# The second norm's output made feature-major by transposing DMAs instead of TensorE

**Profile.** One profiled execution on the slowest core, in us unless ns is written; L12 is line 12 of the kernel. 1 busy time (PEld: TensorE's weight loads), 2 busy tenths in 40 slices (PEclk: granted clock), 3 DMA queues, 4 the chain that ended last, 5 costly groups with the idle time before them and its releaser, 6 DMA issues.

```text
span 2203.1 us, 33998 instructions; the slowest of 8 cores (2195.6 to 2203.1 us)
## 1 busy us (share of the span) xinstructions
PE 2136.4 (97%) x12718; PEld 1207.3 (55%) x12816; DVE 921.5 (42%) x1688; ACT 835.5 (38%) x1688; POOL 106.0 (5%) x204
## 2 busy tenths in 40 slices
PE   5799999999999999999999999999999999999998
PEld 3346566556556656564445555555555555444443
DVE  4555533553354336432444545454545453000023
ACT  3653431452155225512445555555555553000010
POOL 1000010001000100010000000000000001001000
PEclk9899999999999999999999999999999999999999
DMA  9746381528343743475334434343433335937288
GB/s 159 187 128 144 100 147 30 134 78 150 51 125 79 129 81 114 85 125 126 149 138 105 77 58 77 58 77 60 75 61 74 65 71 96 186 82 134 50 227 296
DMA packets 82653, 241.79 MB, mean 110 GB/s; under 512 B 7598, under 2 KB 45610, under 8 KB 68650
## 3 DMA queue, kind: packets, MB, share of 16 engines
q0 software_dynamic: 28800, 133.95, 35.7%
q1 hardware_dynamic: 51100, 96.22, 13.6%
q10 hardware_dynamic: 2592, 9.44, 1.1%
HBM read 327.63 MB, written 46.35 MB: 170 GB/s over the span
## 4 chain that ended last, share of the span: by engine, by line
PE 91%; DMA 4%; ACT 2%; issue 1%; DVE 1%; POOL 0%; DVEq 0%; ACTq 0%; SPq 0%; POOLq 0%
PE ps L675 31%; PE ps L610 17%; PE ps L691 15%; PE ps L653 6%; PE ps L482 6%; PE ps L473 5%; PE ps L491 3%; DMA arena<-xall 2%; DMA arena<-xs 2%; PE ps L456 1%; PE ps L624 1%; PE ps L501 1%; PE ps L511 1%; PE ps L589 1%; PE ps L595 1%
## 5 line engine op out<-in xcount | busy, mean ns | idle before, releaser
L675 PE MATMUL ps<-arena 128*128 128x384 bf16 (+1 forms) x4224 | 689.7, 326 | 2.5 <-DVE arena L1153 2.5
L675 PEld LDWEIGHTS ps<-arena 128*128 128x128 bf16 x4224 | 409.7, 97 | 282.0 <-issue 4.9
L610 PE MATMUL ps<-arena 128*128 128x384 bf16 (+1 forms) x2304 | 380.1, 326 | 0.0
L691 PE MATMUL ps<-arena 128*128 128x512 bf16 x1552 | 340.4, 379 | 2.1 <-DVE arena L1241 0.4
L610 PEld LDWEIGHTS ps<-arena 128*128 128x128 bf16 x2304 | 224.5, 98 | 147.1
L691 PEld LDWEIGHTS ps<-arena 128*128 128x128 bf16 x1584 | 155.0, 98 | 187.4 <-issue 0.8
L1195 DVE SCALAR_TENSOR_TENSOR arena<-arena 128x1184 f32<-128x1184 f32 x88 | 127.7, 1451 | 263.0 <-ACT arena L911 260.2
L838 ACT ACTIVATE arena<-ps 128x386 f32<-128x386 f32 x144 | 69.9, 491 | 273.1 <-PE ps L610 234.2
L482 PE MATMUL ps<-arena 128*128 128x512 bf16 x640 | 149.2, 379 | 0.0
L653 PE MATMUL ps<-arena 128*128 128x512 bf16 (+1 forms) x626 | 138.2, 379 | 1.7 <-DVE arena L1139 0.8
L473 PE MATMUL ps<-arena 128*128 128x512 bf16 x601 | 136.2, 379 | 2.2
(11 more groups left out here) (145 smaller groups left out, 2027.8 us busy)
## 6 DMA issues: line engine op xcount, KB each, us to landing
arena<-wup POOLq DMA_DIRECT2D x44, 1024.0 KB, 7.9
arena<-wg POOLq DMA_DIRECT2D x48, 512.0 KB, 11.6
arena<-wdn POOLq DMA_DIRECT2D x44, 512.0 KB, 8.9
arena<-xall SPq DMA_DIRECT2D x17, 1024.0 KB, 7.5
arena<-sr SPq DMA_DIRECT2D x64, 256.0 KB, 3.5
nr_s<-arena SPq DMA_DIRECT2D x64, 256.0 KB, 2.2
x1d<-arena SPq DMA_DIRECT2D x9, 1024.0 KB, 4.1
arena<-x1d SPq DMA_DIRECT2D x9, 1024.0 KB, 11.8
```

Of the source, the lines that this page charges most:

```text
L610: ins = e.matmul(ps[:, bank * 512:bank * 512 + c1 - c0], lhsT=G[i % 6][:, kc, :], rhs=hT[:, kc, 126 + c0:126 + c1], start=(kc == 0), stop= ...
L675: ins = e.matmul(ps[:, bank * 512:bank * 512 + c1 - c0], lhsT=wb[:, kc, hf * 128:(hf + 1) * 128], rhs=h2T[:, kc, c0:c1], start=(kc == 0), ...
L691: ins = e.matmul(PSf(bank), lhsT=actT[:, kc, 128 * t:128 * t + 128], rhs=DS[down_slot(pc)][:, kc % 4, :], start=(kc == 0), stop=(kc == NJ ...
```

**Timings so far.**

| | before |
|---|---|
| time, median of 3 runs | 2208.35 us (2207.57 to 2209.82) |
| profiled execution: time / span of the slowest core | 2204.61 / 2203.1 us |
| spans of the 8 cores | 2195.6 to 2203.1 us |
| TensorE matmuls busy | 2136.4 us (97%) |
| VectorE / ScalarE busy | 921.5 (42%) / 835.5 us (38%) |
| TensorE's share of the chain that ended last | 91% |
| output projection, first matmul to last | 1013.1 to 1158.3 us |

**Task.**

```python
m = sigmoid(g_a) * a + sigmoid(g_r) * r             # pooling and retention branches, merged
x1 = x + rmsnorm(m @ w_out, g_post_mix)
h2 = rmsnorm(x1, g_pre_ffn)                         # x1 / rms(x1) * g_pre_ffn
up = h2 @ w_up                                      # 2048 -> 11264
c = causal_dwconv(up_ext, conv_w, conv_b)           # 3 taps, needs the 2 tokens before
f = (gelu(c[..., D_FF:]) * c[..., :D_FF]) @ w_down
y = x1 + rmsnorm(f, g_post_ffn)
```

**Change tried.** TensorE's transposes of the nine 128-token tiles and VectorE's evictions go. VectorE takes over the last scaling from ScalarE and multiplies the norm weight in at the same time; the weight comes broadcast to all partitions by one more load (`GF`, 8 KB a partition). SyncE then issues one transposing DMA a tile from `bb` to `h2T`. The context tile is still transposed by TensorE, behind the projection of tile 2. The three `UP` weights wait for the last of these DMAs as well as for the end of the projection. `h2T` is put 28 bytes further, with rows of 1168 columns.

```diff
-UNITS = [(0, 0), (0, 1), (1, 0), (1, 1), (2, 0), "h2", (2, 1), (0, 2), (1, 2), (2, 2)]
+UNITS = [(0, 0), (0, 1), (1, 0), (1, 1), (2, 0), (2, 1), (0, 2), (1, 2), (2, 2)]
...
-        h2T = V("hT", 36928, BF16, "p (k n) -> p k n", k=16)
+        h2T = V("hT", 37376, BF16, "p (k n) -> p k n", k=16)[:, :, 14:1168]
...
# TensorE
-                if t > 0:
-                    transpose_h2(t - 1)
+                if t == 2:
+                    transpose_ctx()
...
-                w.wait_ge(v_h2, (3, 6, 9)[c])
+                w.wait_ge(v_h2, "ctx")
+                for t in range(3 * c + 1, 3 * c + 4):
+                    w.wait_ge(d_h2[t], "all")
...
# ScalarE
-                if t >= 2:
-                    w.wait_ge(p_h2, t - 2)
+                if t == 2:
+                    w.wait_ge(p_h2, "ctx")
+                if t > 2:
+                    w.wait_ge(d_h2[t - 2], "all")
...
-                w.wait_ge(v_b, ("rs2", t))
-                w.wait_own(a_b)
-                e.activation(out=bb[t % 2][0:nr, :], in_=bx[t % 2][0:nr, :], func=AF.Copy,
-                             scale=stat[0:nr, 43 + 4 * t:44 + 4 * t]).then_inc(a_b.h, a_b.up(("xb", t)))
...
# VectorE
-                if t > 0:
-                    evict_h2(t - 1)
+                if t == 2:
+                    evict_ctx()
...
+                w.wait_ge(d_gf, "all")
+                e.scalar_tensor_tensor(out=bb[t % 2][0:nr, :], in0=bx[t % 2][0:nr, :], scalar=stat[0:nr, c + 3:c + 4],
+                                       in1=GF[0:nr, :], op0=ALU.mult, op1=ALU.mult).then_inc(
+                    v_b.h, v_b.up(("xb", t)))
...
# GpSimd, load_up
                 if j < 5:
                     w.wait_ge(p_out, 9)
+                    w.wait_ge(d_h2[9], "all")
...
# SyncE
             load_bx(1)
+            e.dma_start(out=GF, in_=gvec[2].partition_broadcast(128)).then_inc(d_gf.h, d_gf.up("all", 16))
             for t in range(10):
                 if t > 0:
                     w.wait_ge(v_b, ("x1", t))
                     e.dma_start(out=x1d[t - 1], in_=bx[t % 2]).then_inc(d_x1[t % 2].h, d_x1[t % 2].up(t, 16))
+                    w.wait_ge(v_b, ("xb", t))
+                    c0, c1 = cols_of(t)
+                    e.dma_start_transpose(out=h2T[:, :, c0:c1], in_=bb[t % 2]).then_inc(
+                        d_h2[t].h, d_h2[t].up("all", 16))
                 if t + 2 < 10:
                     load_bx(t + 2)
```

More of the change, by code:

```diff
@@ L188, in build_program @@
     wdn_in = din("wdn", [4, 11, 128, 2048])
-    gvec = din("gvec", [2, D])
+    gvec = din("gvec", [3, D])
     tab_in = din("tab", [128, 520])
@@ L235, in build_program @@
         place(A["st"], B_W, ("sret", 4 * NF), ("sr", 4 * NF), ("sa", 4 * NF))
-        place(B_MISC, B_W, ("bx0", 8192), ("bx1", 8192), ("yg", 8192), ("bb0", 4096), ("bb1", 4096), ("GB", 8192))
+        place(B_MISC, B_W, ("bx0", 8192), ("bx1", 8192), ("yg", 8192), ("bb0", 4096), ("bb1", 4096), ("GB", 8192), ("GF", 8192))
         place(B_W - 16384, B_W, ("UT", 16384))
@@ L288, in build_program @@
         d_wo = [S("d_wo%d" % i) for i in range(16)]
+        d_h2 = [S("d_h2%d" % i) for i in range(10)]
+        d_gf = S("d_gf")
         d_bx = [S("d_bx%d" % i) for i in range(2)]
@@ L301, in build_program @@
                   d_np, d_sc0, d_sc, d_nc, d_misc, d_gb] + d_x + d_ht + d_wk[0] + d_wk[1] + d_qk + d_v + d_g + d_mask + d_st + d_sto
-                 + d_wo + d_bx + d_x1 + d_ut + d_up + d_dn + d_fg + d_fx + d_dx + d_y)
+                 + d_wo + d_h2 + [d_gf] + d_bx + d_x1 + d_ut + d_up + d_dn + d_fg + d_fx + d_dx + d_y)
         hT = V("hT", 40960, BF16, "p (k n) -> p k n", k=16)
@@ L365, in build_program @@
         GB = V("GB", 8192)
+        GF = V("GF", 8192)
         UT = [V("UT", 8192, BF16, "p (k n) -> p k n", boff=8192 * i, k=16) for i in range(2)]
@@ L628, in tensor_program, with transpose_ctx @@
                         release((2 * bank, 2 * bank + 1), (v_m, ("a", hp, fc, c)))
[L630 to L635, removed]
+            def transpose_ctx():
+                w.wait_ge(v_b, ("xb", CTX))
+                claim(8, 9, 10, 11)
+                pv = PSb(4, 2)
                 for kc in range(16):
[L637 to L640, removed]
+                    ins = e.transpose(out=pv[:, kc * 128:kc * 128 + 2], in_=bb[0][0:2, kc * 128:(kc + 1) * 128],
+                                      identity=identb[0:2, 0:2])
+                ins.then_inc(p_h2.h, p_h2.up("ctx"))
+                release((8, 9, 10, 11), (v_h2, "ctx"))
             for t in range(10):
@@ L656, in tensor_program @@
                 release(range(2 * base, 2 * base + 8), (v_b, ("yg", t)))
-                if t > 0:
-                    transpose_h2(t - 1)
+                if t == 2:
+                    transpose_ctx()
             k = 0
             for item in UNITS:
-                if item == "h2":
-                    transpose_h2(9)
-                    continue
                 un, c = item
@@ L1146, in vector_program, with evict_ctx @@
                             v_m.h, v_m.up(("m", hp, n)))
[L1148 to L1154, removed]
+            def evict_ctx():
+                w.wait_ge(p_h2, "ctx")
+                e.tensor_copy(out=h2T[:, :, 0:2], in_=PSb(4, 2).rearrange("p (k n) -> p k n", k=16)[:, :, 0:2]).then_inc(
+                    v_h2.h, v_h2.up("ctx"))
             w.wait_own(v_m)
@@ L1181, in vector_program @@
                 e.reciprocal(out=stat[0:nr, c + 3:c + 4], in_=stat[0:nr, c + 3:c + 4]).then_inc(
-                    v_b.h, v_b.up(("rs2", t)))
+                    v_b.h, v_b.up())
+                w.wait_own(v_b)
+                w.wait_ge(d_gf, "all")
+                e.scalar_tensor_tensor(out=bb[t % 2][0:nr, :], in0=bx[t % 2][0:nr, :], scalar=stat[0:nr, c + 3:c + 4],
+                                       in1=GF[0:nr, :], op0=ALU.mult, op1=ALU.mult).then_inc(
+                    v_b.h, v_b.up(("xb", t)))
             def history(un):
@@ L1219, in act @@
                                 op=ALU.mult).then_inc(v_cv.h, v_cv.up(("act", j)))
-            evict_h2(9)
             w.wait_own(v_b)
@@ L1437, in load_bx @@
                 if t >= 2:
-                    w.wait_ge(a_b, ("xb", t - 2))
+                    w.wait_ge(v_b, ("xb", t - 2))
                     if t >= 3:
@@ L1625 @@
         [col16(g_pre_mix), col16(g_pre_ffn), col16(gn_gain), col16(pool_scale), consts, convtab], axis=1))
-    gvec = np.stack([A_(g_post_mix), A_(g_post_ffn)], axis=0)
+    gvec = np.stack([A_(g_post_mix), A_(g_post_ffn), A_(g_pre_ffn)], axis=0)
     ident = np.eye(128, dtype=f32)
```

**Effect.** The edit saved 0.6% of the run time.

| | before | after |
|---|---|---|
| time, median | 2209.09 us (4 runs) | 2196.12 us (4 runs, 2194.37 to 2199.17) |
| ratio to before, 95% interval | | 0.994 (0.9917 to 0.9964) |
| profiled execution: time / span of the slowest core | 2204.61 / 2203.1 us | 2196.29 / 2194.7 us |
| TensorE matmuls busy | 2136.4 us | 2128.8 us |
| first matmul of the output projection to first of the down projection, 8 cores | 837.2 to 839.1 us | 827.8 to 828.0 us |

The kernel is faster, by 0.4 to 0.8%.

What follows compares the result with a forecast made beforehand. TensorE was taken to bound the kernel around the output and up projections. Of 12.3 us removed, 4.8 us of wait and 1.8 us of slow matmuls remain: 5.7 us gained, 2202.5 us predicted, range 2195.5 to 2222.

Steps and rivals of the forecast that it cites:

- the direction: Whole kernel: faster, 5.7 us gained; chances faster 0.55, within 0.2% 0.17, slower 0.28.
- What was removed: TensorE's chain, output to up projection: transposes 8.0 us, wait for VectorE's last eviction 2.5, slow matmuls 1.8; together 12.3 us.
- The statistics of the last tile: From output projection's end, statistics, residual and VectorE scaling take 12.5 us; TensorE meanwhile has six up units, 15.7 us.
- The transposing DMA: Last tile's DMA before the third column group: 8 us, about 3 hidden, leaving 4.8 us wait and 1.8 us slow matmuls.
- The mechanism: At the up projection, TensorE waits for whatever the last transposing DMA takes beyond about 3 us, and slow matmuls return.
- The strongest way to be slower: Transposing DMAs outlast a tile's 13.8 us; at 18.5 us each, nine end some 50 us late, kernel about 2245 us.
- a risk for the weights: Held-back up weights have another six units, 15.7 us, to land; the first of three probably does.

**Why the direction was right and the gain twice what was forecast.**

The main cause of the outcome is TensorE's own time. The stretch that the change touches was a chain of TensorE work almost without gaps, and nine tiles' transposes, 0.89 us each, 8.0 us together, are no longer in it. With those transposes put back as idle work, and everything else as changed, 6.4 to 7.2 of the 9.2 to 11.3 us came back; the rest of the 8.0 is about the 1.2 us wait for the last transposing DMA, which the idle transposes filled. What else was gained, about 2.6 us (4.3 on the three cores where the clock had fallen), is a wait between the two projections for VectorE's eviction, which another order of PSUM banks removes by itself.

**What was removed: right.** The forecast took off 8.0 us of transposes, 2.5 us of a wait for VectorE's eviction at the seam between the two projections and 1.8 us of slow matmuls (at a granted clock of 0.50) behind that wait, 12.3 us. The first two are in the trace on every core: the output projection fell from 144.9 to 138.6 us (seven transposes) and the seam behind it, from the start of its last matmul to the first up matmul, from 3.8 to 0.2 us (one transpose and the wait); the ninth transpose stood among the up units. The slow matmuls are not on every core: before, cores 0, 1 and 6 had them, and there the stretch was 1.6 to 1.9 us longer than on the others. The forecast had read them on one core and taken them for all; that the slowest core was one of the three is luck. With another order of PSUM banks in the kernel before, and no transposing DMA, the wait and the slow matmuls went and nothing else: 834.5 to 834.8 us instead of 837.2 to 839.1.

**The statistics of the last tile: right.** Its chain from the end of the projection to the issue of its DMA was put at 12.5 us and took 12.6; the six up units (16 matmuls each) that do not need the last tile, and that TensorE has in that time, were put at 15.7 and took 15.8.

**The transposing DMA: the term that was mis-sized.** The forecast said "with its pieces small I take 8 us", and from it 4.8 us of wait and 1.8 us of slow matmuls given back. It landed 4.3 us after its issue, though its packets are indeed small (2080 of about 250 bytes). The wait was 1.2 to 1.3 us on every core, and behind it the clock did not fall. So 1.2 us of the 12.3 were given back and not 6.6: 11.1 us, against 11.0 to 11.3 measured on the three cores with slow matmuls before (839.1 to 827.8 on the slowest) and 9.2 to 9.5 on the others. With 4.3 us in the place of 8, the forecast's own sum is about 11 us gained and 2197 us in all; the measured 2196.12 lies only 0.6 us inside the lower end of its range. The mechanism was right: with that DMA done twice, so that it ended 4.3 us later, TensorE waited 5.5 to 5.7 us, and the stretch took 5.6 to 7.4 us longer. What exceeds the added wait, 1.3 to 3.0 us, is put down to slow matmuls, which show on all eight cores and which the forecast had put at 1.8.

The Trainium skill, page "VectorE: DVE Perf Modes", section "The three transpose paths", gives 1309 ns for a transpose of one 128x128 block by DMA. One after the other, the 16 blocks of a tile would take 21 us by that, an estimate. The trace does not agree: all 16 landed within 4.3 us.

**The strongest way to be slower: not by the forecast's path, but the change itself shuts a near one.** The forecast feared DMAs of 18.5 us, as the up weights take, that pile up. None of the nine piled up, each landing in 4.2 to 4.9 us on the slowest core, and in 6.7 at most on any, against a tile's 13.8 us of matmuls. But when the three up weights are loaded at the end of the projection, as before, the last of the nine lands after 13.9 to 16.3 us and the kernel is slower than before, 2209.7 against 2205.7 us: as the queues show it, the weights hold up the plain store that stands ahead of the DMA in SyncE's queue (14.0 us to landing on the slowest core instead of 4.6), and the DMA with it. Holding the weights back is worth 11.8 to 14.6 us, more than the whole gain. The forecast treated that line as a risk for the weights (it asked whether they still come in time, which they do) and not as what lets the DMA land early.

**The medians.** They differ by 13.0 us, the touched stretch by 9.2 to 11.3. The interval of the ratio, 8.0 to 18.3 us, holds both, and a later set of 28 runs of the kernel before had a median 3.4 us lower (2205.67), so the part beyond 11.3 us needs no cause in the change.

**What to carry to other kernels.**

Work that stands in the chain of the engine that sets the time is worth its own length, even in pieces of 0.9 us, if the path that replaces it is hidden everywhere but at its last piece: compute that last piece's path (here 12.6 + 4.3 us) against the work that can run meanwhile (15.8 us). Price the move by the latency of the transfer in the company it will have: look at what else is asked for at that moment and what stands ahead of it in its own queue, and hold back what is not needed yet. And read a wait on an eviction twice: it may be for a buffer and not for data, and then another order of buffers removes it.

**What the runs showed of the hardware.**

- Nine transposing DMAs of 128 x 2048 bf16 values, SBUF to SBUF, landed 4.2 to 4.9 us after their issue on the slowest core (4.2 to 6.7 over all eight), beside loads and stores of 1 MB on the same queue. SyncE is held 1.5 to 2.8 us by the issue of one on that core, against 0.33 us for a plain store of 1 MB.
- With 3 x 1 MB of weights (as written) being loaded through GpSimd's queue, the last of these DMAs landed 13.9 to 16.3 us after its issue, and SyncE was held 13.13 us by that issue on the slowest core. The 1 MB store ahead of it on SyncE's queue landed after 12.4 to 14.9 us, against 3.9 to 4.6 at most in the changed kernel. The Trainium skill, page "DMA: Bandwidth & Descriptors", section "Rules for kernel authors", says that transfers issued from two engines use the same 16 DMA engines, their rings interleaved by packets. The trace agrees as far as it goes: while the store and the weights are both under way, their queues hold 29.4% and 70.8% of the 16 engines' time.
- TensorE's granted clock stayed at 1.00 on all eight cores behind an idle time of 1.2 to 1.3 us in the kernel after. Behind one of 2.5 us before the change it fell on three cores of eight (0.50 between 1163 and 1165 us on the slowest). Behind one of 5.5 to 5.7 us, with the DMA done twice, all eight have matmuls recorded at 524 ns and more where the usual is 326, and the stretch grows by 1.3 to 3.0 us beyond the added wait.
